# A two-layer decoder step on eight cores: the feed-forward's norm and its gate/up products share buffers under finer-grained names

## The chip, the cores and the metric

The kernel runs on all 8 cores of one Trainium2 chip. Every core runs the same program on its own share of the tokens; there is no communication between them. The metric is the device time in microseconds of the slowest core for one execution, so smaller is better.

## What is computed

The reference is one inference step of a two-layer trunk: layer 0 mixes tokens with a dilated windowed attention, layer 1 with a convolution module, and behind each stands a dense SwiGLU feed-forward. The part that matters here is the norm ahead of the feed-forward and the feed-forward itself:

```python
def swiglu(h, w_gate, w_up, w_down):
    return (jax.nn.silu(h @ w_gate) * (h @ w_up)) @ w_down

for i in range(DEPTH):                         # DEPTH = 2
    ...                                        # token mixer, x = x + g1 * out
    h = rms_norm(x, g_ffn[i]) * (1 + sc2) + sh2
    x = x + g2 * swiglu(h, w_gate[i], w_up[i], w_down[i])
```

The model width is 1024 (8 blocks of 128), the hidden width 2816 (22 blocks of 128, called j below). A core holds 2192 columns: 2176 of a prompt (layer 1 needs only columns 128 to 2176) and 16 of samples, which have their own shift and scale.

## The kernel before

**How an order comes about.** The program is a list of operations for each engine (PE, ACT, DVE, POOL, SP). Each operation names what it reads and what it writes as strings; `Prog.add` (L48) turns these names into dependencies, and `emit_one` (L116) into semaphore waits. On every engine the operations stand in the order in which the Python code adds them, and an engine that waits for one operation does not run what stands behind it. `P.barrier` (L87) adds a tiny memset of `bscr` on DVE that writes all names known so far: it waits for everything before it, and all that comes after and touches a name without a writer waits for it.

**Memory.** `hi` is a stack of SBUF space. `ffn` (L762) is called twice, `ffn(0, 0)` at L821 and `ffn(1, 128)` at L948. It releases the space above `xr`, the residual stream, puts a barrier (L765), and allocates `hF`, the normed input of the feed-forward (bf16, all 2192 columns), and the norm's buffers: two each of `sq`, `tmp` and `rstd`.

**The norm** runs over pieces of up to 512 columns. `norm_core` (L369) squares on DVE into `sq`, sums over the width with 8 matmuls against ones on PE, takes ln and exp on ACT into `rstd`, and multiplies `xr` by it on POOL into `tmp`. `norm_prompt` (L382) then applies scale and shift in 8 ACT instructions that write `hF`. `norm_sample` (L388) does the same for the 16 sample columns, with the last two steps on DVE. The first call has five prompt pieces (four of 512 and one of 128), the second four of 512. All of `hF` goes under the one name "hF".

**Gate and up.** Behind the norm stands a second barrier (L774). Then the norm's space is released and given to `aT`, the hidden activations, and to the weight buffers `wg`, `wu` (two each, 256 hidden columns a buffer), `wd` (two) and `gsb` (two). The columns are done in two halves. In a half, the loop over `jq` (11 rounds of two j) has POOL start the loads of `wg` and `wu`, and for each j and each column piece PE makes 8 matmuls for gate and 8 for up into two banks of PSUM; ACT takes silu of the gate bank into `gsb`, and DVE multiplies by the up bank into `aT`. The pieces of the first half are, in this order, 512, 512, 128 and the 16 sample columns in the first call, and 512, 512 and 16 in the second; the second half has 512 and 512. `mmbank` (L265) hands out the 8 banks in turn.

**Down.** After the 11 rounds of a half, eight `wd` loads and their matmuls follow, and DVE adds the result to `xr`. The loads of weights all go through POOL's queue, in the order in which they are added; each waits there until PE has read the buffer's former content.

Of the kernel before, what the change touches and what calls it, by code (L numbers as in the profile page):

```python
# [6 lines left out]
F32, BF16 = mybir.dt.float32, mybir.dt.bfloat16  # L7
# [5 lines left out]
KC = 8  # L13
# [3 lines left out]
NJ = 22  # L17
# [152 lines left out]
def pieces(t0, t1, step=512):  # L170
    out = []
    t = t0
    while t < t1:
        n = min(step, t1 - t)
        out.append((t, n))
        t += n
    return out
# [10 lines left out]
def build(dbg=False, stop=99):  # L188
    nc = bass.Bass("TRN2", target_bir_lowering=False)
    P = Prog()  # L190
# [6 lines left out]
    def din(name, shape, dt=F32):  # L197
        return nc.dram_tensor(name, list(shape), dt, kind="ExternalInput").ap()
# [13 lines left out]
    w_gate = din("w_gate", [2, D, FF])  # L212
    w_up = din("w_up", [2, D, FF])
# [28 lines left out]
    hi = Arena(nc, SB_BASE + 50 * 1024, SB_END)  # L242
# [7 lines left out]
    bscr = pers.alloc("bscr", [128, 1], F32)  # L250
# [31 lines left out]
    def act(out_ap, in_ap, func, reads, writes, bias=None, scale=None):  # L282
        kw = {}
        if bias is not None:
            kw["bias"] = bias
        if scale is not None:
            kw["scale"] = scale
        return P.add("act", lambda e: e.activation(out_ap, in_ap, func, **kw), reads, writes)  # L288

    def dve_tt(out_ap, a, b, op, reads, writes, eng="dve"):  # L290
        return P.add(eng, lambda e: e.tensor_tensor(out_ap, a, b, op), reads, writes)  # L291
# [9 lines left out]
    def dma(q, out_ap, in_ap, reads, writes):  # L301
        return P.add(q, lambda e: e.dma_start(out=out_ap, in_=in_ap), reads, writes, dma=True)

    try:
# [18 lines left out]
        def mres(l, j):  # L323
            return f"modT{l}g{j // 8}"
# [57 lines left out]
        def norm_prompt(x_ap, xres, out_ap, outres, n, idx, l, sh0, mult_eng="pool"):  # L382
            tmp, tn = norm_core(x_ap, xres, n, mult_eng)
            for k in range(KC):
                act(out_ap[:, k, :], tmp[:, k, :n], AF.Identity, (tn, f"Acol{idx}", mres(l, sh0)), outres,
                    bias=modT[:, l, sh0 + k, 0:1], scale=Acol[:, idx, k:k + 1])

        def norm_sample(x_ap, xres, out_ap, outres, idx, l, sh0):  # L388
            n = NS
            tmp, tn = norm_core(x_ap, xres, n)  # L390
            dve_tt(tmp[:, :, :n], tmp[:, :, :n], As[:, idx, :, :], ALU.mult, (tn, f"As{idx}"), (tn,))
            dve_tt(out_ap, tmp[:, :, :n], modT[:, l, sh0:sh0 + 8, 1:], ALU.add, (tn, mres(l, sh0)), outres)
# [331 lines left out]
        NCOL = 2176 + NS  # L724
        xr = hi.alloc("xr", [128, KC, NCOL], F32)
        m_hiB = hi.mark()
# [35 lines left out]
        def ffn(l, cstart):  # L762
            hi.release(m_hiB)
            lo.release(lo.lo)
            P.barrier(lambda e: e.memset(bscr[:], 0.0))  # L765
            hF = lo.alloc("hF", [128, KC, NCOL], BF16)
            alloc_norm(512)
            for (c0, n) in pieces(cstart, 2176, 512):
                norm_prompt(xr[:, :, c0:c0 + n], tuple(f"xr{f}" for f in range(KC)), hF[:, :, c0:c0 + n],
                            ("hF",), n, l * 2 + 1, l, 24)  # L770
            norm_sample(xr[:, :, 2176:NCOL], tuple(f"xr{f}" for f in range(KC)), hF[:, :, 2176:NCOL], ("hF",),
                        l * 2 + 1, l, 24)
            hi.release(m_hiB)
            P.barrier(lambda e: e.memset(bscr[:], 0.0))  # L774
            HW_ = 1168
            aT = hi.alloc("aT", [128, NJ, HW_], BF16)
            wg = [hi.alloc(f"wg{i}", [128, KC, 256], BF16) for i in range(2)]
            wu = [hi.alloc(f"wu{i}", [128, KC, 256], BF16) for i in range(2)]
            wd = [hi.alloc(f"wd{i}", [128, NJ, 128], BF16) for i in range(2)]
            gsb = [hi.alloc(f"gsb{i}", [128, 512], F32) for i in range(2)]  # L780
            halves = [pieces(cstart, 1152) + [(2176, NS)], pieces(1152, 2176)]
            wgv = w_gate[l].rearrange("(k p) f -> p k f", p=128)
            wuv = w_up[l].rearrange("(k p) f -> p k f", p=128)
            cnt_ = [0, 0, 0]
            for half in halves:
                offs = []
                o_ = 0
                for (c0, n) in half:
                    offs.append(o_)
                    o_ += n  # L790
                assert o_ <= HW_
                for jq in range(NJ // 2):
                    wb = cnt_[0] % 2
                    cnt_[0] += 1
                    dma("pool", wg[wb][:], wgv[:, :, jq * 256:(jq + 1) * 256], (), (f"wg{wb}",))
                    dma("pool", wu[wb][:], wuv[:, :, jq * 256:(jq + 1) * 256], (), (f"wu{wb}",))
                    for jj in range(2):
                        j = jq * 2 + jj
                        for (c0, n), of in zip(half, offs):
                            pg, pgn = mmbank()  # L800
                            mm_group(pg[:, :n], [(wg[wb][:, k, jj * 128:(jj + 1) * 128], hF[:, k, c0:c0 + n])
                                                 for k in range(KC)], (f"wg{wb}", "hF"), (pgn,))
                            pu, pun = mmbank()
                            mm_group(pu[:, :n], [(wu[wb][:, k, jj * 128:(jj + 1) * 128], hF[:, k, c0:c0 + n])
                                                 for k in range(KC)], (f"wu{wb}", "hF"), (pun,))
                            gb = cnt_[1] % 2
                            cnt_[1] += 1
                            act(gsb[gb][:, :n], pg[:, :n], AF.Silu, (pgn,), (f"gsb{gb}",))
                            dve_tt(aT[:, j, of:of + n], gsb[gb][:, :n], pu[:, :n], ALU.mult, (f"gsb{gb}", pun),
                                   (f"aT{j}",))  # L810
                for f in range(KC):
                    db = cnt_[2] % 2
                    cnt_[2] += 1
                    dma("pool", wd[db][:], w_down[l, f], (), (f"wd{db}",))
                    for (c0, n), of in zip(half, offs):
                        pb, pbn = mmbank()
                        mm_group(pb[:, :n], [(wd[db][:, j, :], aT[:, j, of:of + n]) for j in range(NJ)],
                                 (f"wd{db}",) + tuple(f"aT{j}" for j in range(NJ)), (pbn,))
                        resid_evac(pb, pbn, f, c0, n, l, 40)
# [9 lines left out]
        hF = lo.alloc("hF", [128, KC, NCOL], BF16)  # L829
# [22 lines left out]
        for c in range(KC):  # L852
            wb = c % 2
            dma("pool", wa[wb][:], w_pw1[:, :, c * 128:(c + 1) * 128], (), (f"wa{wb}",))
            dma("pool", wgt[wb][:], w_pw1[:, :, D + c * 128:D + (c + 1) * 128], (), (f"wgt{wb}",))
            for (c0, n) in allp:
                pa, pan = mmbank()
                mm_group(pa[:, :n], [(wa[wb][:, k, :], hF[:, k, c0:c0 + n]) for k in range(KC)], (f"wa{wb}", "hF"), (pan,))
                pg, pgn = mmbank()
# [69 lines left out]
        for half in range(2):  # L929
            hb = 128 + half * 1024  # L930
            for c in range(KC):
# [5 lines left out]
                for pc in range(2):  # L937
                    c0 = hb + pc * 512
# [179 lines left out]
```

How the kernel before makes its waits and increments, by code:

```python
    def emit_one(self, e, eng):  # L116
        cnt_sems = self.cnt_sems
        waited = {}
        nw = 0
        for op in self.ops[e]:
            waits = {}
            for d in op.deps:
                if d.dma:
                    waits[d.sem] = max(waits.get(d.sem, 0), d.target)
                else:
                    if d.eng == e and (e == "pe" or not SELF_SYNC):
                        continue
                    s = cnt_sems[d.eng]
                    waits[s] = max(waits.get(s, 0), d.count)
            if op.dma and op.target > 16:
                waits[op.sem] = max(waits.get(op.sem, 0), op.target - 16)
            for s, v in waits.items():
                if waited.get(s, 0) < v:
                    eng.wait_ge(s, v)
                    waited[s] = v
                    nw += 1
            ins = op.fn(eng)
            if op.dma:
                ins.then_inc(op.sem, 16)
            elif op.signal:
                ins.then_inc(cnt_sems[e], 1)
        if e == "sp":
            for s, v in self.final.items():
                if waited.get(s, 0) < v:
                    eng.wait_ge(s, v)
        return nw
```

## Time and profile before

| what | value |
|---|---|
| median of the two runs shown | 4263.31 us (4177.24 and 4349.38) |
| the profiled execution | 4178.74 us |
| its span on the slowest core (core 0) | 4177.2 us |
| spans of the other cores | 4150.0 to 4170.0 us |
| busy share of PE / DVE / ACT / POOL | 69% / 34% / 24% / 9% |
| first feed-forward of core 0: first barrier, second barrier, first gate matmul | 2123.09, 2214.93, 2223.03 us |
| second feed-forward: the same three | 3507.84, 3591.73, 3598.26 us |

All moments are microseconds from the first instruction of core 0. A row of the time line gives the start, the time from the first to the last of the instructions that were merged into it, the engine, the line, the operation, the tiles written and read, the shape and the count, and in brackets how long the engine had been idle and what ended that. Nearly every matmul stands on L278, since a helper adds it, so the tiles tell which one it is.

### The profile page before, as it was taken

What the parts mean: (1) busy time and instruction counts of PE and PEld (TensorE: products, weight loads), DVE (VectorE), ACT (ScalarE), POOL (GpSimd) and SP (SyncE); (2) the same over time, 40 slices, a digit from 0 to 9 for tenths busy, and PEclk for the clock granted to TensorE, in tenths of its full rate; (3) what the DMA queues carried; (4) which work ended last, traced back from release to release, by engine and by line L of the source; (5) the groups of instructions that cost most, each with busy time, mean ns of one, the idle gap of its engine ahead of it and who ended that gap; (6) DMA issues with size and microseconds to landing.
All of it is one profiled execution on the core that took longest, in us unless ns stands there. A gap on an engine that the chain in (4) does not pass through costs nothing.

```text
span 4177.2 us, 58530 instructions; the slowest of 8 cores (4150.0 to 4177.2 us)
## 1 busy us (share of the span) xinstructions
PE 2872.1 (69%) x20860; PEld 1535.2 (37%) x21070; DVE 1432.5 (34%) x2770; ACT 993.7 (24%) x2198; POOL 392.8 (9%) x354
## 2 busy tenths in 40 slices
PE   1258777777787786845447999927467763599991
PEld 0135444444453444434223554403223321244440
DVE  2325454544544545354241211121203235121213
ACT  2432222222222121211022201031064743210100
POOL 0100000000000000013031001031000002210103
PEclk8568777777776777755678999968778996799995
DMA  9941010111111101039504435404930000354632
GB/s 176 195 65 44 16 41 19 40 24 33 24 33 26 40 17 40 19 62 167 134 0 59 68 63 75 72 0 52 25 26 0 1 1 1 51 75 70 73 66 81
DMA packets 228349, 216.44 MB, mean 52 GB/s; under 512 B 46176, under 2 KB 188128, under 8 KB 227040
## 3 DMA queue, kind: packets, MB, share of 16 engines
q0 software_dynamic: 157232, 146.85, 24.2%
q1 hardware_dynamic: 70832, 65.83, 8.0%
q8 instruction: 173, 2.83, 0.3%
q14 instruction: 112, 0.92, 0.1%
HBM read 326.53 MB, written 32.96 MB: 86 GB/s over the span
## 4 chain that ended last, share of the span: by engine, by line
PE 55%; DVE 14%; DMA 8%; ACT 8%; issue 8%; POOL 4%; another core or an unknown queue 2%; DVEq 1%; ACTq 0%; POOLq 0%; SPq 0%
PE ps_b L278 54%; DMA wst<-w_mod 4%; POOL tmp L291 4%; ACT dg L288 4%; DVE Pb L291 3%; DVE rDs L617 3%; DVE Nacc L291 3%; ACT hF L288 2%; DMA Kc<-ck 1%; DMA wo_sb<-w_o 1%; DVE Dsl L291 1%; DVE sq L291 1%; DVEq L134 1%; ACT rstd L288 1%
## 5 line engine op out<-in xcount | busy, mean ns | idle before, releaser
L278 PE MATMUL ps_b<-hT,wq 128*128 128x512 bf16 (+3 forms) x2704 | 487.6, 340 | 27.6 <-DMA wq<-wqkv 21.1
L278 PE MATMUL ps_b<-hF,wg 128*128 128x512 bf16 (+2 forms) x1888 | 357.7, 327 | 132.2 <-DMA wg<-w_gate 129.2
L278 PE MATMUL ps_b<-hF,wu 128*128 128x512 bf16 (+2 forms) x1911 | 359.6, 326 | 1.3
L278 PE MATMUL ps_b<-Pb,Vb 128*128 128x128 bf16 (+2 forms) x976 | 179.6, 272 | 238.1 <-DVE Pb L291 123.3
L278 PEld LDWEIGHTS ps_b<-hT,wq 128*128 128x128 bf16 x2752 | 239.1, 104 | 278.9 <-issue 71.5
L278 PE MATMUL ps_b<-aT,wd 128*128 128x512 bf16 (+2 forms) x1906 | 321.2, 325 | 6.7 <-DVE aT L291 4.9
L291 DVE TENSOR_TENSOR aT<-gsb,ps_b 128x512 bf16<-128x512 f32 (+1 forms) x242 | 135.0, 558 | 530.8 <-PE ps_b L278 507.7
L278 PE MATMUL ps_b<-uT,dg 128*128 128x512 bf16 x972 | 223.2, 388 | 114.4 <-ACT dg L288 113.2
L288 ACT ACTIVATE gsb<-ps_b 128x512 f32<-128x512 f32 (+1 forms) x242 | 119.3, 493 | 691.3 <-PE ps_b L278 690.6
L278 PE MATMUL ps_b<-wq,hT 128*128 128x128 bf16 x4736 | 282.8, 222 | 0.0
L278 PEld LDWEIGHTS ps_b<-wq,hT 128*128 128x128 bf16 x4736 | 279.6, 125 | 0.0
L278 PEld LDWEIGHTS ps_b<-hF,wg 128*128 128x128 bf16 x1936 | 160.8, 98 | 297.1 <-issue 132.7
L291 DVE TENSOR_TENSOR Pb<-Pf,Eb 128x128 bf16<-128x128 f32 (+3 forms) x712 | 215.2, 305 | 151.7 <-ACT Pf L288 58.2
L288 ACT ACTIVATE Pf<-ps_b 128x264 f32<-128x264 f32 (+3 forms) x296 | 132.4, 456 | 470.7 <-PE ps_b L278 399.8
L481 DVE CAST KT<-ps_b 128x512 bf16<-128x512 f32 (+1 forms) x152 | 103.0, 677 | 391.1 <-PE ps_b L278 391.1
L288 ACT ACTIVATE dg<-ident,wdw_sb 128x128 bf16<-128x128 bf16 x496 | 197.8, 401 | 127.1 <-DVE bscr L888 79.4
L278 PEld LDWEIGHTS ps_b<-hF,wu 128*128 128x128 bf16 x1936 | 160.7, 98 | 167.3 <-issue 1.9
L278 PEld LDWEIGHTS ps_b<-aT,wd 128*128 128x128 bf16 x1936 | 156.5, 97 | 171.4 <-issue 5.7
L299 DVE SCALAR_TENSOR_TENSOR xr<-ps_b,modT,xr 128x512 f32<-128x512 f32 (+1 forms) x112 | 77.7, 694 | 345.6 <-PE ps_b L278 344.7
L278 PEld LDWEIGHTS ps_b<-Pb,Vb 128*128 128x128 bf16 x976 | 72.6, 109 | 323.5 <-issue 318.6
L291 POOL TENSOR_TENSOR tmp<-xr,rstd 128x4096 f32<-128x4096 f32 (+2 forms) x22 | 154.4, 7019 | 358.5 <-ACT rstd L288 358.5
L278 PEld LDWEIGHTS ps_b<-uT,dg 128*128 128x128 bf16 x992 | 97.2, 99 | 239.8 <-issue 129.4
(154 smaller groups left out, 2977.9 us busy)
## 6 DMA issues: line engine op xcount, KB each, us to landing
wst<-w_mod POOLq DMA_DIRECT2D x24, 1024.0 KB, 15.6
wg<-w_gate POOLq DMA_DIRECT2D x44, 512.0 KB, 6.4
wu<-w_up POOLq DMA_DIRECT2D x44, 512.0 KB, 8.3
wd<-w_down POOLq DMA_DIRECT2D x32, 704.0 KB, 6.7
wq<-wqkv POOLq DMA_DIRECT2D x24, 768.0 KB, 7.1
xstage<-xT SPq DMA_DIRECT2D x8, 2048.0 KB, 20.1
Kc<-ck POOLq DMA_DIRECT2D x48, 256.0 KB, 8.1
Vc<-ck POOLq DMA_DIRECT2D x48, 256.0 KB, 6.9
```

The source lines that it names most:

```text
L134: eng.wait_ge(s, v)
L278: ins = pe.matmul(out_ap, l, r, start=(i == 0), stop=(i == n - 1))
L288: return P.add("act", lambda e: e.activation(out_ap, in_ap, func, **kw), reads, writes)
L291: return P.add(eng, lambda e: e.tensor_tensor(out_ap, a, b, op), reads, writes)
L299: return P.add(eng, lambda e: e.scalar_tensor_tensor(out_ap, a, s, b, op0, op1), reads, writes)
L481: i=pb[:, :n].rearrange("p (m res) -> p res m", res=r): e.tensor_copy(o, i), (pbn,), ("KT",))
L617: P.add("dve", lambda e: e.reciprocal(rDs[:], Dsl[:]), ("Dsl",), ("rDs",))
```

## The change

The two calls of `ffn` are changed, nothing else.

- The second barrier goes. `wg`, `wu`, `wd` and `gsb` are allocated above the norm's buffers, so they share no space with them. Only `aT` lies on `sq`, `tmp` and `rstd`; the first write of `aT` for each j also names these six buffers and so waits for their last users.
- `hF` gets a name for each norm piece (hF0 to hF4, and hFs for the samples), and a matmul group names only those pieces that its columns lie in.
- The load of the first `wg` and `wu` is started ahead of the norm, and each further one a round ahead in the code (`gu_load`), also across the end of the first half.

```diff
-            for (c0, n) in pieces(cstart, 2176, 512):
-                norm_prompt(xr[:, :, c0:c0 + n], tuple(f"xr{f}" for f in range(KC)), hF[:, :, c0:c0 + n],
-                            ("hF",), n, l * 2 + 1, l, 24)
...
-            hi.release(m_hiB)
-            P.barrier(lambda e: e.memset(bscr[:], 0.0))
-            HW_ = 1168
-            aT = hi.alloc("aT", [128, NJ, HW_], BF16)
+            norm_names = ("sq0", "sq1", "tmp0", "tmp1", "rstd0", "rstd1")
             wg = [hi.alloc(f"wg{i}", [128, KC, 256], BF16) for i in range(2)]
...
+            def hnames(c0, n):
+                if c0 >= 2176:
+                    return ("hFs",)
+                return tuple(f"hF{b_}" for b_ in range((c0 - cstart) // 512, (c0 + n - 1 - cstart) // 512 + 1))
...
+            def gu_load(kk):
+                jq_, wb_ = kk % (NJ // 2), kk % 2
+                dma("pool", wg[wb_][:], wgv[:, :, jq_ * 256:(jq_ + 1) * 256], (), (f"wg{wb_}",))
+                dma("pool", wu[wb_][:], wuv[:, :, jq_ * 256:(jq_ + 1) * 256], (), (f"wu{wb_}",))
+
+            gu_load(0)
+            for (c0, n) in pieces(cstart, 2176, 512):
+                norm_prompt(xr[:, :, c0:c0 + n], tuple(f"xr{f}" for f in range(KC)), hF[:, :, c0:c0 + n],
+                            hnames(c0, n), n, l * 2 + 1, l, 24)
...
+            hi.release(m_hiB)
+            aT = hi.alloc("aT", [128, NJ, HW_], BF16)
...
-                    dma("pool", wg[wb][:], wgv[:, :, jq * 256:(jq + 1) * 256], (), (f"wg{wb}",))
-                    dma("pool", wu[wb][:], wuv[:, :, jq * 256:(jq + 1) * 256], (), (f"wu{wb}",))
+                    if cnt_[0] < 2 * (NJ // 2):
+                        gu_load(cnt_[0])
...
-                                                 for k in range(KC)], (f"wg{wb}", "hF"), (pgn,))
+                                                 for k in range(KC)], (f"wg{wb}",) + hnames(c0, n), (pgn,))
...
+                            extra = ()
+                            if j not in aT_first:
+                                aT_first.add(j)
+                                extra = norm_names
                             dve_tt(aT[:, j, of:of + n], gsb[gb][:, :n], pu[:, :n], ALU.mult, (f"gsb{gb}", pun),
-                                   (f"aT{j}",))
+                                   (f"aT{j}",) + extra)
```

Where this leaves the instructions: first POOL's queue at the first feed-forward, before. `tmp` is the norm's product, `wg` and `wu` are loads.

```order
L302 DMA wo_sb_113<-w_o 128x8x1024
L291 TENSOR_TENSOR tmp_58_118<-xr_112,rstd_60_120 128x4096
...
L291 TENSOR_TENSOR tmp_59_119<-xr_112,rstd_61_121 128x8x16
L302 DMA wg_63_123<-w_gate 128x8x256
L302 DMA wu_65_125<-w_up 128x8x256
L302 DMA wg_64_124<-w_gate 128x8x256
L302 DMA wu_66_126<-w_up 128x8x256
```

And the same place now:

```order
L302 DMA wo_sb_113<-w_o 128x8x1024
L302 DMA wg_62_122<-w_gate 128x8x256
L302 DMA wu_64_124<-w_up 128x8x256
L291 TENSOR_TENSOR tmp_58_118<-xr_112,rstd_60_120 128x4096
...
L291 TENSOR_TENSOR tmp_59_119<-xr_112,rstd_61_121 128x8x16
L302 DMA wg_63_123<-w_gate 128x8x256
L302 DMA wu_65_125<-w_up 128x8x256
```

The first pair of loads stands ahead of the six products of the norm, the second pair where the first stood.

PE's queue at the same place keeps its order; what its rows wait for is different. Before, from the samples' column sum on (`sq`), with the engine or the DMA whose semaphore a row waits for in brackets:

```order
L278 MATMUL ps_b<-sq_57_117,ones_b_44 128x16 [waits c_dve]
L278 MATMUL ps_b<-sq_57_117,ones_b_44 128x16 x7
L278 MATMUL ps_b<-hF_115,wg_63_123 128x512 [waits c_dve,d_pl2]
...
L278 MATMUL ps_b<-hF_115,wu_65_125 128x512 [waits d_pl3]
...
L278 MATMUL ps_b<-hF_115,wg_63_123 128x16 x8
```

And now:

```order
L278 MATMUL ps_b<-sq_57_117,ones_b_44 128x16 x7
L278 MATMUL ps_b<-hF_115,wg_62_122 128x512 [waits d_pl2,c_act]
...
L278 MATMUL ps_b<-hF_115,wg_62_122 128x512 [waits c_act]
...
L278 MATMUL ps_b<-hF_115,wg_62_122 128x128 [waits c_act]
...
L278 MATMUL ps_b<-hF_115,wg_62_122 128x16 [waits c_dve,c_act]
...
L278 MATMUL ps_b<-hF_115,wg_62_122 128x512 [waits c_act]
```

Each prompt piece waits for ACT alone, and the first wait for DVE (the sample columns of `hF`) stands at the fourth piece of the first j.

The last place is POOL's queue at the end of the first half, before:

```order
L302 DMA wg_64_124<-w_gate 128x8x256
L302 DMA wu_66_126<-w_up 128x8x256
L302 DMA wg_63_123<-w_gate 128x8x256
L302 DMA wu_65_125<-w_up 128x8x256
L302 DMA wd_67_127<-w_down 128x2816
L302 DMA wd_68_128<-w_down 128x2816
```

The two pairs above are those of rounds 9 and 10. And now, where the first pair is that of round 10 and the second that of the other half's round 0:

```order
L302 DMA wg_62_122<-w_gate 128x8x256
L302 DMA wu_64_124<-w_up 128x8x256
L302 DMA wg_63_123<-w_gate 128x8x256
L302 DMA wu_65_125<-w_up 128x8x256
L302 DMA wd_66_126<-w_down 128x2816
L302 DMA wd_67_127<-w_down 128x2816
```

The two first `wd` loads have moved behind one more pair of `wg` and `wu`.

## Rows read from the trace of the kernel before

**Rows 1.** The page: its span line and the gate matmuls among the costliest groups.

```profile
span 4177.2 us, 58530 instructions; the slowest of 8 cores (4150.0 to 4177.2 us)
...
L278 PE MATMUL ps_b<-hF,wg 128*128 128x512 bf16 (+2 forms) x1888 | 357.7, 327 | 132.2 <-DMA wg<-w_gate 129.2
```

**Rows 2.** Chain of waits from 2100 to 2260 us, shares by line.

```profile
by line: PE ps_b L278 38.3%; POOL tmp L291 25.8%; ACT hF L288 16.7%; issue 6.0%; DMA wg<-w_gate 4.5%; ACT rstd L288 4.0%; DVE sq L291 2.8%; DVE xr L299 0.5%; ACTq L134 0.5%; DVE tmp L291 0.2%; DVE hF L291 0.2%; DVEq L134 0.2%; POOLq L134 0.
```

**Rows 3.** Time line of the first feed-forward's norm.

```profile
2123.09 0.06 DVE L765 MEMSET bscr<- 128x1 f32 x1 [0.20 <-DVE xr L291]
...
2133.05 12.00 POOL L291 TENSOR_TENSOR tmp<-xr,rstd 128x4096 f32<-128x4096 f32 x1 [115.16 <-ACT rstd L288]
...
2145.15 7.16 ACT L288 ACTIVATE hF<-tmp,modT,Acol 128x512 bf16<-128x512 f32 x8 [12.24 <-POOL tmp L291]
...
2149.48 4.63 PE L278 MATMUL ps_b<-sq,ones_b 128*128 128x512 bf16 x24 [11.10 <-DVE sq L291]
...
2180.20 7.16 ACT L288 ACTIVATE hF<-tmp,modT,Acol 128x512 bf16<-128x512 f32 x8 [9.10 <-POOL tmp L291]
...
2213.41 0.45 POOL L291 TENSOR_TENSOR tmp<-xr,rstd 128x128 f32<-128x128 f32 x1 [5.37 <-ACT rstd L288]
...
2214.43 0.29 DVE L291 TENSOR_TENSOR hF<-tmp,modT 128x128 bf16<-128x128 f32 x1 [0.17 <-DVE tmp L291]
...
2215.61 0.94 POOL L302 DMA_DIRECT2D wg<-w_gate  x1 [1.74 <-DVE bscr L774]
```

**Rows 4.** Time line of the first feed-forward's gate and up.

```profile
2223.03 3.57 PE L278 MATMUL ps_b<-hF,wg 128*128 128x512 bf16 x8 [68.92 <-DMA wg<-w_gate]
...
2232.70 0.35 PE L278 MATMUL ps_b<-hF,wg 128*128 128x16 bf16 x8
...
2233.11 1.89 PE L278 MATMUL ps_b<-hF,wg 128*128 128x512 bf16 x7
...
2240.91 0.35 PE L278 MATMUL ps_b<-hF,wg 128*128 128x16 bf16 x8
```

**Rows 5.** Time line of the second feed-forward's start.

```profile
3591.23 0.29 DVE L291 TENSOR_TENSOR hF<-tmp,modT 128x128 bf16<-128x128 f32 x1 [0.17 <-DVE tmp L291]
...
3598.26 3.57 PE L278 MATMUL ps_b<-hF,wg 128*128 128x512 bf16 x8 [60.32 <-DMA wg<-w_gate]
...
3607.20 0.35 PE L278 MATMUL ps_b<-hF,wg 128*128 128x16 bf16 x8
...
3614.51 0.35 PE L278 MATMUL ps_b<-hF,wg 128*128 128x16 bf16 x8
```

**Rows 6.** Landing after issue: first wg and wu, then second wg and wu.

```profile
DMA to landing us min/median/max: 7.2/8.0/8.9
...
DMA to landing us min/median/max: 10.7/12.1/13.5
```

**Rows 7.** Second feed-forward, end of half one: POOL, both wd landings, PE.

```profile
3732.45 0.87 POOL L302 DMA_DIRECT2D wg<-w_gate  x1 [12.94 <-PE ps_b L278]
...
3734.18 1.11 POOL L302 DMA_DIRECT2D wd<-w_down  x2
...
DMA to landing us min/median/max: 10.9/12.3/13.7
...
3746.52 1.89 PE L278 MATMUL ps_b<-hF,wg 128*128 128x512 bf16 x8
...
3762.46 2.75 PE L278 MATMUL ps_b<-aT,wd 128*128 128x512 bf16 x12 [1.18 <-DVE aT L291]
```

**Rows 8.** Stretches: length, engines' busy time (instructions), granted clock, DMA share, GB/s.

```profile
2223.00:2234.00 11.00, 10.92 (x67) 5.33 (x70) 1.83 (x4) 2.94 (x5) 0.00 (x0) 0.82 0.94 128
2234.00:2300.00 66.00, 65.38 (x506) 35.58 (x514) 14.68 (x32) 13.24 (x32) 7.01 (x8) 1.00 0.50 65
```

**Rows 9.** Time line near 90 us: squares on DVE, a load issued on POOL.

```profile
90.75 4.43 DVE L291 TENSOR_TENSOR sq<-xstage 128x4096 bf16<-128x4096 f32 x1 [3.65 <-DMA xstage<-xT]
...
92.26 0.87 POOL L302 DMA_DIRECT2D wst<-w_mod  x1 [13.13 <-PE ps_b L278]
```

More of the change, by code:

```diff
@@ L767, in ffn @@
             alloc_norm(512)
-            for (c0, n) in pieces(cstart, 2176, 512):
-                norm_prompt(xr[:, :, c0:c0 + n], tuple(f"xr{f}" for f in range(KC)), hF[:, :, c0:c0 + n],
-                            ("hF",), n, l * 2 + 1, l, 24)
-            norm_sample(xr[:, :, 2176:NCOL], tuple(f"xr{f}" for f in range(KC)), hF[:, :, 2176:NCOL], ("hF",),
-                        l * 2 + 1, l, 24)
-            hi.release(m_hiB)
-            P.barrier(lambda e: e.memset(bscr[:], 0.0))
-            HW_ = 1168
-            aT = hi.alloc("aT", [128, NJ, HW_], BF16)
+            norm_names = ("sq0", "sq1", "tmp0", "tmp1", "rstd0", "rstd1")
             wg = [hi.alloc(f"wg{i}", [128, KC, 256], BF16) for i in range(2)]
@@ L780, in ffn @@
             gsb = [hi.alloc(f"gsb{i}", [128, 512], F32) for i in range(2)]
+            top_ = hi.mark()
+            def hnames(c0, n):
+                if c0 >= 2176:
+                    return ("hFs",)
+                return tuple(f"hF{b_}" for b_ in range((c0 - cstart) // 512, (c0 + n - 1 - cstart) // 512 + 1))
+            wgv = w_gate[l].rearrange("(k p) f -> p k f", p=128)
+            wuv = w_up[l].rearrange("(k p) f -> p k f", p=128)
+            def gu_load(kk):
[6 more added lines that the diff above has]
+                            hnames(c0, n), n, l * 2 + 1, l, 24)
+            norm_sample(xr[:, :, 2176:NCOL], tuple(f"xr{f}" for f in range(KC)), hF[:, :, 2176:NCOL], ("hFs",),
+                        l * 2 + 1, l, 24)
+            HW_ = 1168
+            hi.release(m_hiB)
+            aT = hi.alloc("aT", [128, NJ, HW_], BF16)
+            assert hi.mark() <= m_hiB + 2 * (8192 + 16384 + 2048)
+            hi.release(top_)
+            aT_first = set()
             halves = [pieces(cstart, 1152) + [(2176, NS)], pieces(1152, 2176)]
@@ L801, in ffn @@
                             mm_group(pg[:, :n], [(wg[wb][:, k, jj * 128:(jj + 1) * 128], hF[:, k, c0:c0 + n])
-                                                 for k in range(KC)], (f"wg{wb}", "hF"), (pgn,))
+                                                 for k in range(KC)], (f"wg{wb}",) + hnames(c0, n), (pgn,))
                             pu, pun = mmbank()
                             mm_group(pu[:, :n], [(wu[wb][:, k, jj * 128:(jj + 1) * 128], hF[:, k, c0:c0 + n])
-                                                 for k in range(KC)], (f"wu{wb}", "hF"), (pun,))
+                                                 for k in range(KC)], (f"wu{wb}",) + hnames(c0, n), (pun,))
                             gb = cnt_[1] % 2
```

## The prediction

> **What bounds the kernel now.** I read the page first. Its group of gate matmuls shows what the change is about: PE idles 132.2 us just before them, and 129.2 us of that end with a load of `wg`, in two idle stretches [rows 1]. A releaser only names what came last, so I went on to the chain of waits around the first feed-forward. There the norm's product on POOL holds 25.8%, ACT's scale and shift 16.7%, the load of `wg` 4.5% [rows 2]: while PE idles, the norm runs, and only its last few microseconds are the load.
>
> The time line says how the norm is chained [rows 3]. POOL multiplies a piece, ACT writes that piece of `hF` in eight instructions, then takes ln and exp of the next sum, and only then can POOL go on: one piece after the other, from the barrier at 2123.09 to the last write of `hF`, which ends at 2214.43 + 0.29 = 2214.72. PE is done with all six column sums at 2149.48 + 4.63 = 2154.11. Then come the second barrier, the issue of the load at 2215.61, and the first gate matmul at 2223.03 [rows 4]. From there PE is full: in the stretch behind it, it is busy 65.38 of 66 us at a granted clock of 1.00 [rows 8]. So PE sets the time in the feed-forward, and what counts is how early PE gets to the work that now starts at 2223.03, and in the second feed-forward at 3598.26 [rows 5].
>
> **The change, step by step.** *The norm's chain* is the same operations in the same order on DVE, ACT and POOL, so its end, 2214.72 here and 3591.23 + 0.29 = 3591.52 in the second call, is taken as it is. Ahead of it on POOL now stand two load issues of about 0.9 us. POOL's first product starts at 2133.05, some 10 us behind the barrier, so they fit. Nor do they disturb the squares on DVE beside them: near 90 us a load was issued in 0.87 us in the middle of a square that took 4.43 us [rows 9].
>
> *What PE can do early* follows from its order. Behind the six sums stands j = 0 with the prompt pieces first and the samples' piece last, and PE doesn't pass a row that waits. The first piece can run from 2154.1 (its `hF` is there at 2145.15 + 7.16 = 2152.31), and the last prompt piece when its `hF` is there, at 2180.20 + 7.16 = 2187.36 [rows 3]. All of that is over before 2214.72. The samples' piece needs the last step of the norm, so PE stops there: of 88 passes over a j (22 in each half of each call) only the prompt pieces of one in each call move ahead, however long the norm is.
>
> *First feed-forward.* The samples' piece starts some 0.1 us behind 2214.72, takes 2233.11 - 2232.70 = 0.41 us [rows 4], and j = 1 starts at 2215.23 instead of 2233.11: 17.88 us earlier. Not all of it is kept. The first prompt pieces of j = 0 now take 2232.70 - 2223.03 = 9.67 us, those of j = 1 take 2240.91 - 2233.11 = 7.80, since the first eight matmuls after the idle stretch take 3.57 us against 1.89 [rows 4]: they run at the lower of the clock's two levels, 1.2 GHz, and the granted clock of that stretch is 0.82 on the mean, of the next 1.00, 2.4 GHz [rows 8]. In the changed kernel PE again has nothing to do from about 2190 to 2214.8, so I let j = 1 pay these 1.87 us. Gain 16.0 us.
>
> *Second feed-forward.* A j costs 3614.51 - 3607.20 = 7.31 us, 6.90 of it prompt. j = 1 now starts at 3607.20 + 0.41 = 3607.61, then at 3591.52 + 0.1 + 0.41 = 3592.03: 15.58 us earlier. The ramp is 3607.20 - 3598.26 - 6.90 = 2.04 [rows 5]. Gain 13.5 us.
>
> Whether the ramp is paid again decides 3.9 us. The rows show it only after idle stretches of 60.32 and 68.92 us [rows 4, 5], and here the engine idles about 25 us. The Trainium skill (TensorE: Matmul & The Clock Gate, "Why this matters for your kernels") says to leave no idle gaps between bursts of matmuls, since an idle engine falls back to its low clock; that speaks against work spread in bursts as here. By that rule the sum is 29.5 us, without it 33.4. No row shows the 25 us case; I take the ramp as paid.
>
> *ACT and DVE behind it.* ACT has its silu of j = 0 only behind the norm, so three prompt pieces wait for it in PSUM. ACT is free when its last exp ends, just before POOL's 2213.41 [rows 3]; the first silus then run while PE does the samples' piece and the first of j = 1, for which ACT has over 1 us before the first bank is wanted again at 2215.23. So I cost it at nothing. Without that cover it is at most the three silus in a row: an ACT instruction of this size takes 7.16 / 8 = 0.9 us [rows 3], so 2.7 us in each call. The new wait of `aT` for the norm's buffers costs nothing: on DVE it stands behind the norm's last write.
>
> *The second pair of loads* stays behind the norm's last product on POOL (free at 2213.86), but is now needed sooner: at the end of j = 1, 2215.23 + 1.87 + 8.21 = 2225.3, for `wu` about 1.7 us later. Lower bound of its landing, by the first pair in the queue before: `wg` 2213.95 + 7.2 = 2221.2, `wu` 2214.85 + 8.9 = 2223.8, in time. Upper bound, by the second pair, which queued behind the first: 10.7 and 13.5, so 2224.7 and 2228.4, 1.4 us late [rows 6]. In the second call, issued at about 3590.8 and needed at 3592.03 + 2.04 + 7.31 = 3601.4 and 3603.1, the upper bound is 2.1 us late for `wu`. The pair is alone in the queue like the first, so I take no wait; 3.5 us is the price if I am wrong.
>
> *The first `wd`* of a half now queues behind the load for the next half's round 0, one round later than before. Its set lands `wd` at 3734.18 + 10.9 = 3745.1, 12.6 us after the set's first issue at 3732.45 [rows 7]. Moved to where round 10 starts (3746.52, issue 0.5 later), that is 3759.7; PE wants it at 3762.46. It holds by 2.8 us, and the first call's longer rounds leave more. If it landed like the second `wd` (13.7 after 3734.7, so 16.0 after the set), it would be 0.6 us late: nothing in the sum, 1 us at most.
>
> **Sum.** 16.0 + 13.5 = 29.5 us of the profiled execution's 4178.74: 4149.2, 0.7% less. The profiled execution is like the faster of the two runs shown, 1.9 to 2.0% below their median of 4263.31, which lies midway between two runs that far apart; the prediction is for executions like it. A difference under 2% (84 us) is about what a measurement of this kernel can't tell from no change.
>
> **Rivals.**
> - *The ramp is not paid*: PE is back at 2.4 GHz at once. 33.4 us, so 4145. The bursts of j = 0 speak for it, the 25 us of idle time against. Chance 0.10.
> - *Late transfers*: the second pair comes as its upper bound has it, and `wd` is late. 29.5 - 3.5 - 2 = 24, so 4155. The set of two pairs shows loads landing later when they queue [rows 6]; but there is less in flight now. 0.08.
> - *POOL is locked out by the squares.* DVE's squares run back to back from the barrier; if the load issue had to wait for three of them (3 x 4.43), POOL's first product would come at about 2138.3 instead of 2133.05: 5.2 us of chain in each call, 19 us gained, 4160. For it: that product took 12.00 us beside the squares [rows 3]. Against it: the load issued beside a square [rows 9]. The Trainium skill (SBUF — State Buffer, "Who interferes with whom") has a DVE instruction with two SBUF inputs contend with a POOL instruction that reads SBUF, not with one that only writes; by that, and by the row, the issue is free. 0.04.
> - *The early pieces don't run early*, and only the load and the barrier go from the path: 2223.03 - 2214.83 = 8.2 and 3598.26 - 3591.62 = 6.6 us, so 4164. It would need PE to be held by something else in its queue; I found nothing. 0.05.
> - *Slower than before: the clock stays low.* The place is the feed-forward behind the norm. If the scattered bursts made PE stay at 1.2 GHz there, each j would cost its 6.9 us of prompt work again. From 5 of the 88 passes on the gain is gone (29.5 / 6.9), from 17 on the kernel is slower by 2%. Against it: behind an idle stretch of 68.92 us dense matmuls got a granted clock of 1.00 within the same 11 us [rows 4, 8]. 0.03.
> - My forecast has 0.70. More than 2% faster would need 84 us, about the whole wait of PE in both norms (2154.1 to 2214.8 is 60.7 us in the first), which its order excludes.
>
> **How the numbers follow.** Forecast 4149. The cases from 4145 to 4164 hold 0.97. A run's end also moves by itself: the eight cores, with equal work, ended from 4150.0 to 4177.2 [rows 1], so I add about 15 us on either side: 4130 to 4180. Every case but the slow clock, in its longer form, is within 2% of 4178.74: same 0.95; faster 0.03 for a gain I don't see, slower 0.02.
>
> **What would show it.** In the profile after: the norm as long as before, 91.6 us from barrier to the last `hF`; gate matmuls of 128x512 in three (second call: two) bursts inside it; then an idle stretch of about 25 us that ends with DVE's `hF`, not with a load; the end of j = 1 in the first call at 102.2 us from the barrier, 118.2 before; PE without a wait for `wg`, `wu` or `wd` from there on. If PE waits for `wg` at j = 2, or for `wd` at the end of a half, the transfers were mis-sized. If the norm is longer, POOL's new issues or PE's bursts disturb it. If the gain is under 20 us with none of these, the early pieces were not the gain I take them for.

## The result, and the profile after

The changed kernel takes 0.9935 times as long as before, with a 95% interval of 0.9924 to 0.9946: 27 us of 4179.0, the median of the kernel before beside it; its own median is 4152.72. Executions in which some cores were granted a lower clock are left out of every ratio here, and of one experiment below only two executions were left (4150.1 and 4184.66 us), so that it has no ratio and is read by its stages. The forecast was 4149 us, within 2%.

The page of after, its span and the gate matmuls, answers to [rows 1]. The third row is the down matmuls.

```profile
span 4143.4 us, 58737 instructions; the slowest of 8 cores (4112.3 to 4143.4 us)
...
L278 PE MATMUL ps_b<-hF,wg 128*128 128x512 bf16 (+2 forms) x1936 | 368.9, 331 | 93.5 <-DVE hF L291 57.2
...
L278 PE MATMUL ps_b<-aT,wd 128*128 128x512 bf16 (+2 forms) x1936 | 323.2, 326 | 4.7 <-DVE aT L291 4.7
```

The idle time of PE ahead of the gate matmuls went from 132.2 to 93.5 us, and no load ends it any more: 57.2 us of it, in two stretches, end with DVE's last write of `hF`. The down matmuls have no wait for `wd`.

The time line of the first feed-forward on core 4, all engines, shows where the early work lies. It answers to [rows 3, 4].

```profile
2120.75 0.06 DVE L765 MEMSET bscr<- 128x1 f32 x1 [0.20 <-DVE xr L291]
...
2121.42 0.88 POOL L302 DMA_DIRECT2D wg<-w_gate  x1 [106.00 <-DVE bscr L765]
2122.29 0.88 POOL L302 DMA_DIRECT2D wu<-w_up  x1
...
2130.64 12.04 POOL L291 TENSOR_TENSOR tmp<-xr,rstd 128x4096 f32<-128x4096 f32 x1 [7.46 <-ACT rstd L288]
...
2151.37 8.82 POOL L291 TENSOR_TENSOR tmp<-xr,rstd 128x4096 f32<-128x4096 f32 x1 [8.69 <-ACT rstd L288]
...
2151.58 2.36 PE L278 MATMUL ps_b<-hF,wg 128*128 128x512 bf16 x8
...
2167.59 3.57 PE L278 MATMUL ps_b<-hF,wg 128*128 128x512 bf16 x8 [11.93 <-ACT hF L288]
...
2185.10 1.01 PE L278 MATMUL ps_b<-hF,wg 128*128 128x128 bf16 x8 [11.22 <-ACT hF L288]
...
2211.57 0.94 POOL L302 DMA_DIRECT2D wg<-w_gate  x1
...
2212.03 0.29 DVE L291 TENSOR_TENSOR hF<-tmp,modT 128x128 bf16<-128x128 f32 x1
2212.19 1.08 ACT L288 ACTIVATE gsb<-ps_b 128x512 f32<-128x512 f32 x2
2212.51 0.88 POOL L302 DMA_DIRECT2D wu<-w_up  x1
...
2212.58 0.36 PE L278 MATMUL ps_b<-hF,wg 128*128 128x16 bf16 x8 [25.62 <-DVE hF L291]
...
2213.01 3.57 PE L278 MATMUL ps_b<-hF,wg 128*128 128x512 bf16 x8
...
2223.37 1.89 PE L278 MATMUL ps_b<-hF,wg 128*128 128x512 bf16 x8
...
2225.10 1.89 PE L278 MATMUL ps_b<-hF,wu 128*128 128x512 bf16 x8
```

The three prompt pieces of j = 0 run inside the norm (the third is that of 128 columns). Then PE stands still for 25.62 us, until DVE has written the sample columns; behind them it begins j = 1 at the low level of its clock (3.57 us for eight matmuls, where 1.89 is the rate at the high level) and reaches j = 2 at 2223.37, 102.6 us behind the barrier, where 102.2 was named. The norm ends 2212.32 - 2120.75 = 91.57 us behind the barrier, and before it was 91.63 [rows 3].

The second feed-forward of the same core, PE alone, is of the same pattern (compare [rows 5]); its barrier is at 3487.79.

```profile
3534.66 3.57 PE L278 MATMUL ps_b<-hF,wg 128*128 128x512 bf16 x8 [13.21 <-ACT hF L288]
...
3571.64 0.36 PE L278 MATMUL ps_b<-hF,wg 128*128 128x16 bf16 x8 [31.54 <-DVE hF L291]
...
3572.07 3.57 PE L278 MATMUL ps_b<-hF,wg 128*128 128x512 bf16 x8
...
3581.27 1.89 PE L278 MATMUL ps_b<-hF,wg 128*128 128x512 bf16 x8
```

Behind the norm PE is as dense as before [rows 8]. The columns of these stretches are those named there:

```profile
2213.00:2224.00 11.00, 11.00 (x73) 5.27 (x71) 3.61 (x8) 2.39 (x7) 0.39 (x1) 0.80 0.75 95
2224.00:2290.00 66.00, 66.00 (x515) 35.56 (x514) 14.73 (x33) 13.25 (x32) 7.51 (x9) 1.00 0.50 65
```

The granted clock is 0.80 on the mean while PE starts again and 1.00 in the 66 us behind it.

Two kernels' spans also differ by what each core does elsewhere, so I measure a feed-forward by its stage: from its first barrier to the next barrier of the program, the mean over the eight cores of the profiled execution. All kernels of this study, the experiments too, by that measure in microseconds:

| kernel | first | second | ratio to before, 95% interval |
|---|---|---|---|
| before | 603.4 | 565.8 | |
| the change | 589.0 | 552.4 | 0.9935 (0.9924 to 0.9946) |
| one name for `hF` | 596.6 | 558.6 | 0.9973 (0.9961 to 0.9984) |
| load behind the norm | 601.9 | 565.0 | 0.9997 (0.9985 to 1.0009) |
| idle stretch filled | 586.8 | 551.1 | 0.9928 (0.9904 to 0.9952) |
| samples in the second half | 586.1 | 550.3 | 0.9925 (0.9908 to 0.9942) |
| the same, two pairs early | 585.0 | 544.9 | none |
| norm pipelined | 564.0 | 524.5 | 0.9808 (0.9780 to 0.9837) |
| all norms pipelined | 560.8 | 524.0 | 0.9680 (0.9658 to 0.9702) |

The change gives 14.4 us in the first call and 13.4 in the second, 27.8 together. The stage between them (the convolution's norm, 91.8 us) is as before.

### The profile page after: what moved, and what is told of

It is laid out like the page before. It is cut to its first block, busy times and chain, and to the rows that moved or that the text cites. A ratio compares the mean times of both kernels' runs of the same rounds, so it can differ in the third digit from the quotient of the medians.

```text
span 4143.4 us, 58737 instructions; the slowest of 8 cores (4112.3 to 4143.4 us)
## 1 busy us (share of the span) xinstructions
PE 2897.8 (70%) x21070; PEld 1536.0 (37%) x21070; DVE 1429.1 (34%) x2768; ACT 993.9 (24%) x2198; POOL 394.2 (10%) x354
## 4 chain that ended last, share of the span: by engine, by line
PE 55%; DVE 14%; ACT 9%; DMA 8%; issue 7%; POOL 4%; another core or an unknown queue 2%; DVEq 1%; ACTq 0%; POOLq 0%; SPq 0%
PE ps_b L278 54%; ACT dg L288 4%; DMA wst<-w_mod 4%; POOL tmp L291 4%; DVE Pb L291 3%; DVE rDs L617 3%; DVE Nacc L291 3%; ACT hF L288 2%; DMA Kc<-ck 2%; DMA wo_sb<-w_o 1%; DVE Dsl L291 1%; DVE sq L291 1%; ACT rstd L288 1%; DVEq L134 1%
## 5 line engine op out<-in xcount | busy, mean ns | idle before, releaser
L278 PE MATMUL ps_b<-hF,wg 128*128 128x512 bf16 (+2 forms) x1936 | 368.9, 331 | 93.5 <-DVE hF L291 57.2
L278 PE MATMUL ps_b<-sq,ones_b 128*128 128x512 bf16 (+2 forms) x248 | 82.0, 501 | 152.4 <-DVE sq L291 150.5
```

What stands on the lines that cost most here:

```text
L278: ins = pe.matmul(out_ap, l, r, start=(i == 0), stop=(i == n - 1))
```

## The experiments

My theory was that of the forecast: the early prompt pieces of one j, and the load with its barrier, make the gain, less a restart of PE at its low clock. The rivals were that only one of the two parts makes it, that the restart costs nothing or is no matter of the idle time, and that something else than the samples' piece holds PE.

### One name for `hF`

```diff
             def hnames(c0, n):
-                if c0 >= 2176:
-                    return ("hFs",)
-                return tuple(f"hF{b_}" for b_ in range((c0 - cstart) // 512, (c0 + n - 1 - cstart) // 512 + 1))
+                return ("hF",)
```

(and "hFs" in the call of `norm_sample` likewise.) The early load and the missing barrier stay; no piece can run early.

> The changed kernel with its early load and without the second barrier, but with all of the normed input under one name again, so that every gate and up matmul waits for the whole norm. Measured per call: the stretch from the norm's barrier to the barrier (or final norm) behind the feed-forward, mean of the eight cores: 603.4 and 565.8 us before, 589.0 and 552.4 us with the change. My theory (gain = removed load wait + prompt pieces of j = 0 done early): the prompt pieces go back behind the norm, so only the load wait is saved, 6.6 and 6.4 us (gate starts 6.86 and 6.6 us behind the norm's end on the mean core before, 0.26 and 0.15 with the change): stretches of 596.8 and 559.4, ratio 0.997, gate's first group right behind the norm's end. Rival (the early pieces bring nothing, the whole gain is the load and the barrier): as the changed kernel, 589.0 and 552.4, ratio 0.9935. Rival (the load is worth nothing): 603 and 566, ratio 1.000.

It gave 6.8 and 7.2 us of the 14.4 and 13.4. PE's time line on core 3, with the idle time in the bracket:

```profile
2214.74 3.57 PE L278 MATMUL ps_b<-hF,wg 128*128 128x512 bf16 x8 [60.65 <-DVE hF L291]
```

The wait for the load is gone and DVE's last write of `hF` ends the idle stretch, but that stretch is whole.

### Load behind the norm

```diff
-            gu_load(0)
             for (c0, n) in pieces(cstart, 2176, 512):
...
             norm_sample(xr[:, :, 2176:NCOL], tuple(f"xr{f}" for f in range(KC)), hF[:, :, 2176:NCOL], ("hFs",),
                         l * 2 + 1, l, 24)
+            gu_load(0)
```

The fine names stay; the first pair is issued where it was before.

> The changed kernel with its fine names, but with the first pair of weight loads issued behind the norm. My theory: the prompt pieces of j = 0 may start as soon as their part of the norm is written, but have no weights, so nothing can run early; what is left is the barrier, about 1.7 us a call (the load is issued right behind the last product of the norm instead of 1.75 us later): stretches of 601.7 and 564.1 us (mean of the cores), ratio 0.999, and PE's wait ahead of the first gate group ends with the load again. With the run that has only the early load this would say that the two parts don't add: 13 + 3.4 alone, 27.8 together. Rival (the fine names alone bring the early pieces): at least 7 us a call, stretches of 596 and 559.

It gave 1.5 and 0.8 us. On core 0:

```profile
2226.02 3.57 PE L278 MATMUL ps_b<-hF,wg 128*128 128x512 bf16 x8 [68.52 <-DMA wg<-w_gate]
```

The pieces of `hF` lie ready and there are no weights to use them with. The two parts alone give 14.0 and 2.3 us, both together 27.8: some 11.5 us exist only where both are done. So the two rivals that one part makes the gain fall.

### Idle stretch filled

Ahead of the samples' piece of j = 0, PE does throwaway matmuls into a bank that the samples' group then overwrites (work is added, none left out).

```diff
+                            if half is halves[0] and j == 0 and c0 >= 2176:
+                                def fill(pe, o=pg[:, :512], w=wg[wb], reps=34 if l == 0 else 140):
+                                    for _ in range(reps):
+                                        ins = pe.matmul(o, w[:, 0, 0:128], w[:, 2:4, :], start=True, stop=True)
+                                    return ins
+                                P.add("pe", fill, (f"wg{wb}",), (pgn,))
```

> The changed kernel, with matmuls on weights ahead of the samples' piece of the first j (34 in the first call, 140 in the second) into the bank that this piece then overwrites: added work whose result is thrown away, sized to end just before the norm does. My theory (behind the idle stretch of 25.6 and 31.5 us PE starts at the lower clock level and j = 1 pays for it, 10.36 and 9.20 us instead of 8.2 and 7.31): j = 1 takes 8.2 and 7.3, stretches are 2.1 and 1.9 us shorter, 586.9 and 550.5, ratio 0.9925. Rival (j = 1 is slow for another reason: ACT's silus and DVE's products of j = 0 come late and hold PSUM banks): j = 1 stays at 10.4 and 9.2 us. If the added matmuls end too late, the wait for the norm vanishes and the stretch grows by the overshoot.

PE on core 6, in the first call and at the end of j = 1 of the second:

```profile
2207.65 10.24 PE L823 MATMUL ps_b<-wg 128*128 128x512 bf16 x34 [15.94 <-ACT rstd L288]
...
2218.13 1.89 PE L278 MATMUL ps_b<-hF,wg 128*128 128x512 bf16 x8
...
2226.34 1.89 PE L278 MATMUL ps_b<-hF,wg 128*128 128x512 bf16 x8
...
3595.49 1.89 PE L278 MATMUL ps_b<-hF,wu 128*128 128x512 bf16 x8 [0.75 <-DMA wu<-w_up]
```

With work up to the end of the norm, j = 1 takes 2226.34 - 2218.13 = 8.21 us; in the changed kernel it took 2223.37 - 2213.01 = 10.36 on core 4, the least of the eight cores, and 10.73 on their mean. The restart is real, it costs 2.15 us there and 2.5 on the mean, and idleness is its cause: filling it takes it away. In the second call the stage came to 551.1, not 550.5, and the last row tells part of the reason: with PE sooner at j = 2, the second pair of weights was late, here by 0.75 us and on four of the eight cores by 0.2 to 0.8. On this core its `wu` landed 10.2 us behind its issue, on the four without a wait 7.4 to 7.6. The first row shows one thing more. The filler could not start with PE's idle stretch; it waited 15.94 us for a PSUM bank, whose last reader was ACT's ln of the norm's sums.

### Samples in the second half

```diff
-            halves = [pieces(cstart, 1152) + [(2176, NS)], pieces(1152, 2176)]
+            halves = [pieces(cstart, 1152), pieces(1152, 2176) + [(2176, NS)]]
```

The first half then needs nothing of the norm's last step, so that if the samples' piece is what holds PE, PE goes on.

> The changed kernel with the 16 sample columns moved from the first half of the columns to the second, so that no row of the first half waits for the last step of the norm. My theory (what stops PE in the norm is the samples' piece at the fourth place, and behind it the 8 PSUM banks, since ACT has its silus behind the norm): PE goes on with j = 1 until the banks are used up, one prompt piece more in the first call (from about 2203 us, when ACT frees the sums' banks) and two in the second, so j = 1 ends some 5 and 8 us earlier; 0.8 us of sample work per call moves to later. Stretches of 584.8 and 545.1 us, ratio 0.991. Rival (ACT's place behind the norm limits at once, PE gains nothing): 589.0 and 552.4, ratio 0.9935.

PE did go on with j = 1, but the gain was 2.9 and 2.1 us beyond the change, where 4.2 and 7.3 were expected. PE on core 4, first and second call:

```profile
2206.99 3.57 PE L278 MATMUL ps_b<-hF,wg 128*128 128x512 bf16 x8 [15.95 <-ACT rstd L288]
2214.80 3.57 PE L278 MATMUL ps_b<-hF,wu 128*128 128x512 bf16 x8 [4.24 <-ACT rstd L288]
...
2223.87 1.89 PE L278 MATMUL ps_b<-hF,wg 128*128 128x512 bf16 x8 [0.82 <-DMA wg<-w_gate]
2226.69 1.89 PE L278 MATMUL ps_b<-hF,wu 128*128 128x512 bf16 x8 [0.94 <-DMA wu<-w_up]
...
3588.55 3.57 PE L278 MATMUL ps_b<-hF,wg 128*128 128x512 bf16 x8 [3.26 <-DMA wg<-w_gate]
```

Two new waits took the place of the one for the samples. The first is for banks: "ACT rstd" ends the idle time, since a bank that `mmbank` hands to j = 1 holds a sum whose ln is still to be taken. The second is the next pair of weights, which POOL still issues behind the norm's last product: 0.82 + 0.94 us in the first call, 3.26 in the second, there with eight more matmuls at the low clock. I had not priced the second pair there.

### The same, two pairs early

```diff
             gu_load(0)
+            gu_load(1)
...
-                    if cnt_[0] < 2 * (NJ // 2):
+                    if 1 < cnt_[0] < 2 * (NJ // 2):
```

Against the run before, this tells the wait for weights from the wait for banks.

> The change with the sample columns in the second half (as the run before had it) and now both first pairs of gate/up weights loaded ahead of the norm. Theory: what was missing in the run with the samples in the second half was the second pair, which POOL issued behind the norm's last product: PE waited 0.82 + 0.94 us for it in the first call and 3.3 us in the second, there with a second spell at the low clock behind it. Then the stages go from 586.1 and 550.3 us to about 584.3 and 545, PE has no wait for wg or wu behind the norm, and the ratio to the kernel before is 0.991. Rival A: the four issues or their 2 MiB delay the norm's squares or POOL's first product; then the norm is longer than 91.3 us by up to 2 us, and the stages stay at about 586 and 547. Rival B: the wait for the weights only hid another one, PE's wait for PSUM banks until ACT has made its silus; then the waits for wg and wu are gone, but the stages stay at 586 and 550 (ratio 0.9925).

The stages went from 586.1 and 550.3 to 585.0 and 544.9. PE on core 5, second call:

```profile
3562.53 3.57 PE L278 MATMUL ps_b<-hF,wg 128*128 128x512 bf16 x8 [9.32 <-ACT rstd L288]
3579.67 3.57 PE L278 MATMUL ps_b<-hF,wu 128*128 128x512 bf16 x8 [13.57 <-ACT rstd L288]
3583.03 3.15 PE L278 MATMUL ps_b<-hF,wg 128*128 128x512 bf16 x8
3586.02 1.89 PE L278 MATMUL ps_b<-hF,wu 128*128 128x512 bf16 x8
```

No core has a row with a wait for a load behind the norm; the waits for banks have stayed. In the second call the missing gain was the second pair (5.4 us with its second spell at the low clock, 545 was expected). In the first it was 1.1 us of the 1.8 that I expected. Four load issues ahead of the norm didn't disturb it: POOL's first product took 12.00 us, as in [rows 3].

### Norm pipelined

```diff
+        def norm_pipe(ncols, xres, hF, names, idx, l, sh0, ahead=2):
+            for i in range(len(ncols) + ahead):
+                if i < len(ncols):
+                    c0, n = ncols[i]
+                    pipe_stats(i, xr[:, :, c0:c0 + n], xres, n)
+                if i >= ahead:
+                    c0, n = ncols[i - ahead]
+                    tmp, tn = pipe_apply(i - ahead, xr[:, :, c0:c0 + n], xres, n)
...
```

`pipe_stats` is the square, the sum, ln and exp, `pipe_apply` is POOL's product, and behind it stand the scale and shift as they were. All else is the change; each piece has its own `rst`.

> The change, and the norm itself software-pipelined: square, sum, ln and exp of a piece stand two pieces ahead of the scale and shift on ACT, with an rstd buffer for each piece. Theory: the norm's length is set by its order (POOL waits 8.7 us for ACT's ln and exp between two products, ACT 9 us for POOL), not by an engine's work. Then POOL runs its products nearly back to back (9.9 + 12.0 + 10 + 8.8 + 8.8 + 2.3 + 0.5 = 52.3 us from the barrier), the sample columns are there at about 53 us, ACT is through its scale and shift at about 61 us and begins the silus, and PE goes on with j=1 at about 64 us, which was 92.3: 28 us less in the first call, 25 in the second, where the norm has one piece less. Stages about 561 and 527 us against 589.0 and 552.4 with the change alone, ratio to the kernel before 0.981. Rival: DVE's squares and POOL's products, which now overlap more, slow each other to 12 to 13 us each; then POOL is done at about 60 us, PE goes on at 70, and the ratio is 0.984. Rival: the order isn't what sets the norm; then nothing moves (0.9935).

The ratio is 0.9808. DVE, POOL, ACT and PE on core 0 in the first call, whose barrier is at 2129.23; the 46.01 us of the second row are POOL's five prompt products:

```profile
2129.40 44.73 DVE L291 TENSOR_TENSOR sq<-xr 128x4096 bf16<-128x4096 f32 x6
...
2139.19 46.01 POOL L291 TENSOR_TENSOR tmp<-xr,rst 128x4096 f32<-128x4096 f32 x5 [7.53 <-ACT rst L288]
2190.28 0.45 POOL L291 TENSOR_TENSOR tmp<-xr,rst 128x128 f32<-128x128 f32 x1 [5.07 <-ACT hF L288]
```

```profile
2182.97 11.64 ACT L288 ACTIVATE hF<-tmp,modT,Acol 128x512 bf16<-128x512 f32 x16 [1.28 <-POOL tmp L291]
2194.64 1.28 ACT L288 ACT_TABLE_LOAD   x1
2195.93 1.08 ACT L288 ACTIVATE gsb<-ps_b 128x512 f32<-128x512 f32 x2
```

```profile
2191.67 0.36 PE L278 MATMUL ps_b<-hF,wg 128*128 128x16 bf16 x8 [7.00 <-DVE hF L291]
...
2196.67 3.26 PE L278 MATMUL ps_b<-hF,wg 128*128 128x512 bf16 x8 [4.43 <-ACT gsb L288]
```

POOL runs its products back to back, so the order, and no engine's work, set the norm's length in both kernels. The sizes within were not those I expected: POOL's products took 46.0 us where I had summed 41.9, beside squares on DVE that now last until 2174.1; the samples' product waits 5.07 us for a `tmp` buffer; and PE goes on with j = 1 at 2196.67 - 2129.23 = 67.4 us behind the barrier, where I expected 64. It waits there for a bank that ACT's silu frees, behind ACT's last scale and shift. In the second call, which has a piece less, the gain was 27.9 us instead of 25. The total came out as expected because these cancel.

### All norms pipelined

The same for the norm ahead of the convolution (one piece ahead) and the final norm (all sums ahead of all products), and the samples in the second half:

```diff
-        for (c0, n) in pieces(0, 2176, 512):
-            norm_prompt(xr[:, :, c0:c0 + n], xres_all, hF[:, :, c0:c0 + n], ("hF",), n, 2, 1, 0)
-        norm_sample(xr[:, :, 2176:NCOL], xres_all, hF[:, :, 2176:NCOL], ("hF",), 2, 1, 0)
+        norm_pipe(ncols2, xres_all, hF, lambda c0, n: ("hF",), 2, 1, 0, ahead=1)
...
```

> As the run with the pipelined norm, and the samples in the second half, and the norm ahead of the convolution (91.8 us from barrier to barrier) pipelined with one piece ahead and two rstd buffers, and in the final norm all the sums ahead of all products. Theory: the norm's order costs the same wherever the norm stands. The convolution's norm goes from 91.8 to about 60 us, the final norm by some 25 us (its five pieces wait for each other in the same way), the feed-forwards as in the run before or 1 to 2 us less each. Sum about 82 + 32 + 25 = 139 to 150 us, ratio to the kernel before 0.964 to 0.967, about 4040 us. Rival: the final norm waits for its output stores; then 0.971.

The ratio is 0.968, and its median is 4059.31 us; it is the fastest version of the study. The convolution's norm fell from 91.8 to 66.4 us. The final norm, from its barrier to the end of the span, took 4143.4 - 4040.11 = 103.3 us on core 4 of the change and 4057.1 - 3976.25 = 80.9 on core 7 here. With the feed-forwards' 84.4 us these make 132, where 139 to 150 were expected. Both gains are smaller than I expected (32 and 25). For the final norm the rows of core 7 name a reason: the later products wait for DVE to read a `tmp` buffer, and DVE's last write waits 2.89 us for an output store, a small part of what the rival said.

```profile
4016.01 21.50 POOL L291 TENSOR_TENSOR tmp<-xr,rst 128x4096 f32<-128x4096 f32 x2 [4.75 <-DVE yst L291]
4042.06 4.38 POOL L291 TENSOR_TENSOR tmp<-xr,rst 128x128 f32<-128x128 f32 x1 [4.55 <-DVE yst L291]
4049.01 0.29 DVE L291 TENSOR_TENSOR yst<-tmp,afin 128x128 f32<-128x128 f32 x1 [2.89 <-DMA yT<-yst]
```

The convolution's norm of the same core, from its barrier at 2686.45, ends with ACT's last scale and shift:

```profile
2697.81 44.57 POOL L291 TENSOR_TENSOR tmp<-xr,rst 128x4096 f32<-128x4096 f32 x5 [31.43 <-ACT rst L288]
...
2747.70 4.58 ACT L288 ACTIVATE hF<-tmp,modT,Acol 128x128 bf16<-128x128 f32 x8
```

POOL's prompt products are through 55.9 us behind the barrier, and ACT's last scale and shift 65.8. The samples in the second half brought 3.2 and 0.5 us against the run before: with the norm pipelined, ACT's silus are what PE waits for, not the samples' piece. On core 0, first call:

```profile
2176.19 3.35 PE L278 MATMUL ps_b<-hF,wg 128*128 128x512 bf16 x8 [8.45 <-ACT gsb L288]
```

## Why the prediction was right, and where its sizes were off

**The norm's chain is taken as it is: right.** 91.57 us to the last `hF`, 91.6 named. The two load issues took 0.88 us each beside a square, and POOL's first product 12.04 us against 12.00 [rows 3]. The rival in which POOL is locked out by the squares falls. The Trainium skill (SBUF — State Buffer, "Who interferes with whom") has a DVE instruction with two SBUF inputs, as a square is, contend with a POOL instruction that reads SBUF, and not with one that only writes it. This agrees: an issue took 0.88 us beside the squares and 0.94 and 0.88 without them, while the product beside squares took 12.04 us and the next full one, without them, 8.82.

**Only one j's prompt pieces move ahead: right.** Three bursts and a stop at the samples' piece, as named, but for the third burst, which is of 128 columns and not of 512. One name for `hF` takes the bursts away and leaves 14.0 us. That is about what the rival "the early pieces don't run early" was priced at (14.8), and it isn't what the change does. The forecast found nothing else that holds PE there; the filled run and the one with the samples in the second half show a wait for a bank that ends 15.9 us into the same stretch. In the changed kernel the norm outlasts it, so it costs nothing.

**The idle stretch of about 25 us that ends with DVE's `hF`: right,** 25.62 us in the first call. That the restart is paid again was the one open choice, 3.9 us of the sum. It is paid: on core 4 10.36 - 8.21 = 2.15 us in the first call and 9.20 - 7.31 = 1.89 in the second, on the mean of the eight cores 10.73 - 8.20 = 2.53 and 9.29 - 7.31 = 1.98, where 1.87 and 2.04 were taken. The filled run shows that idleness causes it. The choice need not have been open. The forecast says that the rows show a restart only after 60.32 and 68.92 us, but the kernel before has one inside this very norm. Its first column sums on core 0 come behind 6.12 us of idle time and take 3.57 us, the next, of the same shape, 1.89:

```profile
2127.83 3.57 PE L278 MATMUL ps_b<-sq,ones_b 128*128 128x512 bf16 x8 [6.12 <-DVE sq L291]
...
2132.16 1.89 PE L278 MATMUL ps_b<-sq,ones_b 128*128 128x512 bf16 x8 [0.76 <-DVE sq L291]
```

The granted clock of 1.00 in the 66 us behind the restart agrees with [rows 8] that dense work brings it back, so the rival that the clock stays low falls. The Trainium skill (TensorE: Matmul & The Clock Gate, "Why this matters for your kernels") tells one to leave no long idle gaps between bursts of matmuls. The rows agree, at the gaps of 6.12 and 11.93 us too.

**ACT's silus at nothing: right.** In the first call the first matmuls of j = 1 need the bank that the first silu reads (eight banks in turn, eight groups in j = 0). ACT begins its silus at 2212.19, and those matmuls start at 2213.01 without a wait; as one silu of this size takes 0.60 us, some 0.2 us were left.

**The second pair and the first `wd` in time: right.** On core 4 the second pair's `wg` landed 5.8 us and its `wu` 7.5 us behind their issue at 2211.57 and 2212.51, and PE wanted them at 2223.37 and 2225.10. Over the eight cores and both calls they took 5.6 to 8.8 and 7.3 to 10.5 us, and the least that was left is 1.65 us, for `wu` on core 2 in the second call. That cover was the thing that the next step needed, and I hadn't said so.

**The first call's 16.0 us: 1.6 too much.** The step was reading terms from core 0 alone, the load's wait above all. There the first gate matmul came 8.1 us behind the second barrier [rows 3, 4], and on the other seven cores 6.6 to 6.8. The same place in before, core 4, all engines:

```profile
2200.67 0.06 DVE L774 MEMSET bscr<- 128x1 f32 x1 [0.20 <-DVE hF L291]
2201.35 0.95 POOL L302 DMA_DIRECT2D wg<-w_gate  x1 [1.74 <-DVE bscr L774]
...
2207.35 3.57 PE L278 MATMUL ps_b<-hF,wg 128*128 128x512 bf16 x8 [67.52 <-DMA wg<-w_gate]
```

That is 1.4 us less than on core 0 on seven of eight cores, 1.2 on the mean. The rest: PE takes the samples' piece 0.26 us behind the last `hF` (2212.58 - 2212.32), not 0.1. The restart is 2.53 - 1.87 = 0.66 dearer on the mean core. And before the change the prompt pieces of j = 0 took 9.90 us on the mean core, not core 0's 9.67, which gives 0.2 back. 16.0 - 1.2 - 0.2 - 0.7 + 0.2 = 14.1, measured 14.4. The profiled core was the slowest, and its load was among the reasons; the wait read from it alone was too long for the mean of the cores. The second call, where core 0's load waits as long as others' (6.5 us against 6.4), came out as summed: 13.4 for 13.5.

**What "over 2% is excluded" rested on: right for this order.** But 84 us is not about the whole wait of PE in both norms. That wait is 60.7 us in the first and 53.6 in the second (3537.9 to 3591.5), so 84 is about three quarters of it. The norm pipelined shows that most of the waits were there to be had (27.8 + 52.9 = 80.7 us, 1.9%), by the order of the norm. It also gave each piece its own `rst`; the pipelined norm of the convolution gained 25.4 us with two, as many as before, so there the order alone made the gain.

## What to carry to other kernels

Finer names and an early load are worth 2.3 and 14.0 us alone here and 27.8 together, since early work needs all of its inputs early; look for the first operation in the in-order queue that still needs the last result, and then for the next load and the next PSUM bank behind it. When the producer is a chain of short handovers between engines, pipelining the producer can be worth more than starting the consumer on its pieces: 52.9 us more in the two feed-forwards, against the 27.8 of the change. And read a removed wait, or a restart, from all cores and not from one.

## What the runs showed that I had not expected

- PE can be held by a norm's statistics through PSUM: `mmbank` hands out banks in turn, and a bank with a sum whose ln stood late in ACT's queue kept the next product waiting 15.9 and 4.2 us.
- In the kernel before, the first load kept PE waiting 1.4 us longer on one of eight cores than on the others, and only in the first of two calls; in the changed kernel the second pair's `wg` landed between 5.6 and 8.8 us behind its issue.
- PE was at its low level behind idle stretches of 6.12, 9.32 and 11.93 us (eight matmuls 3.57 us), and was still at it in the eight behind a wait of 3.26 us that itself followed work at the low level; behind waits of 0.75 to 0.94 us it kept its rate (1.89).
